# Moving the decode V-page loads behind the K-page loads in a DMA queue's order

## The chip, the cores and the metric

The kernel runs on one core of one Trainium2 chip. The metric is the device time of one execution in microseconds (us). Engines are named as in the profile: PE (TensorE, the matrix engine), PEld (its weight loads), DVE (VectorE), ACT (ScalarE), POOL (GpSimd) and SP (SyncE, which here only issues DMAs). Each engine works through its own instruction list in order; engines meet at semaphores.

## What is computed

One layer of a hybrid decoder over 1024 prompt tokens and, with the same weights, over 8 sample sequences of one new token each. Both read one input projection:

```python
h = modulate(rms_norm(x, lw['ln1_g']), sh1, sc1)
xr, gr, q, k, v, iq, ik, iw = jnp.split(h @ lw['w_in'], _split_points(), axis=-1)
xc, conv_new = causal_conv(xr, conv_buf, lw['conv_w'], lw['conv_b'])
hr, h_last = rg_lru(xc, h0, ...)                 # gated linear recurrence
out_a = jax.nn.gelu(gr) * hr
out_b = sparse_attend(q, iq, iw, pos, k_all, v_all, ik_all, k_pos, topk)
mix = jnp.concatenate([rms_norm(out_a, lw['gn_lru_g']), rms_norm(out_b, lw['gn_att_g'])], axis=-1) @ lw['w_out']
x = x + g1[:, None, :] * mix
...
ff = (jax.nn.silu(h2 @ lw['w_gate']) * (h2 @ lw['w_up'])) @ lw['w_down']
```

For the samples, the past keys and values come from a paged cache of 1024 positions for each sequence:

```python
past = (cache_k[l][page_table].reshape(dbsz, past_len, N_KV_HEADS, HEAD_DIM),
        cache_v[l][page_table].reshape(dbsz, past_len, N_KV_HEADS, HEAD_DIM), ...)
```

A page holds 128 positions of 2 heads of 64 values in float32, which is 64 KB. A sequence has 8 pages of K and 8 pages of V, so there are 64 K pages and 64 V pages in all.

## The kernel before

The whole layer is one hand-ordered program. Each engine's list is written out in its own function, and nothing is scheduled automatically, so the order in the code is the order on the engine.

**Stages.** Input projection, index scores and top-k selection come first, then the recurrence (four tiles of 128 channels, c = 0 to 3) together with the prompt's attention (16 groups, tile by KV head). The decode attention of the 8 samples comes next: for each sequence b, PE turns the 8 K pages (`turned_pages(b)`, L3374), ACT copies the turned keys out of PSUM (`page_keys_out(b)`, L1593 and L1596, the semaphore `s_dke`), and PE multiplies them by the queries (`decode_logits(b)`, L3380). Then the output projection runs as 24 groups, `out_group(g)` for g = 0 to 23 (L3427 to L3429: high part by high, low by high, high by low). The decode softmax and the product with the V pages (L3464) are placed between groups 1, 2 and 3. The feed-forward part follows and fills the second half of the time.

**Weights of the output projection.** Each group has a weight tile of 512 KB, `wraw`, in a ring of three (SP loads it, `load_out(g)`, issued at L757). ACT rounds it (`high(u)`, L1382, into `wH`), and POOL makes the remainder (`low(u)`, L1040, into `wL`). PE's `out_group(g)` waits for `wL`.

**ACT's order around the decode attention.** ACT executes its list strictly in this order (the three weight tiles are `U_OUT`, `U_OUT + 1` and `U_OUT + 2`):

```python
            page_keys_out(4)
            for n in range(LT):
                mix_high(1, n)
            high(U_OUT)
            ...
            page_keys_out(5)
            high(U_OUT + 1)
            page_keys_out(6)
```

What is left out copies `nr` (L1653, L1654). PE's `turned_pages(6)` begins with `pe.wait_ge(s_dke, 12)`, which `page_keys_out(5)` fulfils.

**SP's order.** SP issues nearly all DMAs. `pages(dst, name, ready, b)` loads one sequence's 8 pages: it reads 8 page numbers from `pt_sb` into registers (L792) and then issues 8 DMAs of 64 KB (L796). Such a call is called a batch below. Its waits are `s_lh` (c + 1 when recurrence tile c is done; DVE counts it after the `gel` product, L2332, and a drain, L2333), `s_kept` (the selected keys are marked), `s_dkt` (g + 1 when that many sequences' K pages are turned) and `s_hd`. The waits protect the places into which pages go: the buffers lie over the recurrence's arrays and the selection's scratch. Before the three `load_out` calls, SP's list holds these batches from the second recurrence tile on: K 2, V 5, K 0, V 0, K 4, K 5, V 1, V 6.

PE waits once for all 64 K pages, ahead of `turned_pages(0)`, and for each pair of V batches ahead of L3464.

Of the kernel before, what the change touches and what calls it, by code (L numbers as in the profile page):

```python
# [234 lines left out]
def build(nc, a, o):  # L235
    ctx = ExitStack()
    with ctx:
# [3 lines left out]
        def sem(name):  # L241
            return ctx.enter_context(nc.semaphore(name))
# [45 lines left out]
        def at(name, shape, off, dt=F32):  # L288
            return nc.alloc_sbuf_tensor_at(name, shape, dt, offset=off)
# [28 lines left out]
        C_OFF = (RP + 39328, Q5, Q5 + 16384, Q5)  # L318
        C_LEN = (KD * IQK * 4, 8192, 8192, 8192)
        craw = [at(f"craw{j}", [P, KD, w], C_OFF[j]) for j, (_, w) in enumerate(CHUNKS)]  # L320
        cL = [at(f"cL{j}", [P, KD, w], C_OFF[j], F32R) for j, (_, w) in enumerate(CHUNKS)]
        cH = [at(f"cH{j}", [P, KD, w], C_OFF[j] + C_LEN[j], F32R) for j, (_, w) in enumerate(CHUNKS)]

        score = at("score", [P, S_ALL], RP + 39328)
# [59 lines left out]
        kpg = [at(f"kpg{i}", [P, PG, P], RING + 4096 * slot) for i, slot in enumerate((2, 0, 1, 7, 3, 4, 5, 6))]  # L384
        vpg = [at(f"vpg{i}", [P, PG, P], off) for i, off in
               enumerate([Q5 + 8192, Q5 + 12288, IPG, IPG + 4096, Q5, Q5 + 4096, IPG + 8192, IPG + 12288])]
# [163 lines left out]
        s_ivp = [sem(f"index_then_v_pages_loaded{i}") for i in range(NPAIR)]  # L550
        s_pg = sem("k_pages_loaded")
# [128 lines left out]
        def _(sp):  # L680
# [110 lines left out]
            def pages(dst, name, ready, b):  # L791
                _, page = nc.values_load_multi_w_load_instructions(pt_sb[0:1, b * PG:(b + 1) * PG],  # L792
                                                                   engines=[mybir.EngineType.SP],
                                                                   min_val=0, max_val=NPOOL - 1)
                for g in range(PG):
                    sp.dma_start(dst[b][:, g, :],  # L796
                                 a[name][0][bass.ds(page[g], 1)].rearrange("a s k d -> (a s) (k d)")
                                 ).then_inc(ready, 16)
# [8 lines left out]
            sp.wait_ge(s_gx, 9)  # L807
            for b in (6, 3):
                pages(kpg, "cache_k", s_pg, b)
            for c, (key, value) in enumerate(((1, 4), (2, 5), (0, 0))):  # L810
                sp.wait_ge(s_lh, c + 1)
                pages(kpg, "cache_k", s_pg, key)
                pages(vpg, "cache_v", s_ivp[value // 2], value)
            sp.wait_ge(s_lh, LT)
            for b in (4, 5):
                pages(kpg, "cache_k", s_pg, b)
            pages(vpg, "cache_v", s_ivp[0], 1)
            sp.wait_ge(s_kept, NSEL)
            pages(vpg, "cache_v", s_ivp[3], 6)

            def load_out(g):
                n = g % KD
                load_unit(U_OUT + g, out_src[:, :, n * P:(n + 1) * P])

            for g in range(SLOTS):
                sp.wait_ge(s_dkt, g + 1)
                load_out(g)
            pages(vpg, "cache_v", s_ivp[3], 7)
            sp.wait_ge(s_hd, NG)
            sp.dma_start(xT[:, 0:3, :], spill[:, 0:3, :]).then_inc(s_spill, 16)  # L830
            for b in range(2, 4):
# [68 lines left out]
            for v in range(NST):  # L900
                if v + 2 < NST:
                    load_pair(v + 2)
                b = v // 4
# [2791 lines left out]
```

## Time and profile before

| | us |
|---|---|
| median of 3 runs | 1293.5 (1293.41 to 1293.68) |
| the profiled execution, whole | 1293.68 |
| its span, first to last instruction | 1291.7 |
| PE busy | 1255.1 (97%) |
| DVE, ACT, POOL busy | 850.6, 669.5, 742.2 |
| mean granted TensorE clock | 0.995 of full |

The busy times are read as shares of the span: PE works nearly all the time, and the other engines have room on the average. The granted clock is that of PE, as a share of 2.4 GHz. The part that bears on this change is the stretch from 420 us to 530 us, in which SP issues the K and V pages and the first weight tiles of the output projection.

### The profile page before, as it was taken

The numbers are of one execution on the slowest core, as the hardware profiler recorded it, in microseconds if no ns is written. First come the engines' busy times: TensorE is split into PE (matmuls) and PEld (weight loads), VectorE is DVE, ScalarE is ACT, GpSimd is POOL, SyncE is SP. The second block draws the span as 40 slices with busy tenths as digits, with TensorE's granted clock in tenths as the row PEclk, the third lists the DMA queues.
The fourth block names the chain that finished last, engine by engine and source line by source line (L and its number), as shares of the span: only waits on it lengthen the run. The fifth ranks groups of instructions, "written<-read, shape, count | busy, mean of one in ns | idle before, by whom it ended". The sixth has DMA issues, their size and how long they took to land.

```text
span 1291.7 us, 25303 instructions
## 1 busy us (share of the span) xinstructions
PE 1255.1 (97%) x9537; PEld 1153.1 (89%) x9537; DVE 850.6 (66%) x1595; ACT 669.5 (52%) x1151; POOL 742.2 (57%) x477
## 2 busy tenths in 40 slices
PE   6999999989799999999999999999999999999998
PEld 4777999878676667999999999999999999999998
DVE  6777889888688958568963554455545553644595
ACT  5657888968777766455343333333333336211115
POOL 2242448990332103555787787887878857765630
PEclk9999999999899999999999999999999999999999
DMA  9822116432101236655212353432534269999633
GB/s 351 286 71 72 50 41 210 158 131 82 50 1 34 65 108 202 205 167 162 94 67 66 103 193 132 165 131 102 195 131 165 99 232 319 339 340 339 240 128 132
DMA packets 128299, 198.86 MB, mean 154 GB/s; under 512 B 16840, under 2 KB 100112, under 8 KB 117681
## 3 DMA queue, kind: packets, MB, share of 16 engines
q1 hardware_dynamic: 128032, 193.01, 43.7%
q10 hardware_dynamic: 144, 4.23, 0.8%
q8 instruction: 76, 1.25, 0.4%
q14 instruction: 47, 0.38, 0.1%
HBM read 144.07 MB, written 53.18 MB: 153 GB/s over the span
## 4 chain that ended last, share of the span: by engine, by line
PE 80%; DVE 6%; POOLq 3%; POOL 2%; DVEq 2%; ACT 2%; SPq 1%; DMA 1%; issue 1%; ACTq 0%
PE ps L3563 31%; PE ps L3583 15%; PE ps L3247 2%; PE ps L3427 2%; PE ps L3261 2%; PE ps L3429 2%; PE ps L3428 2%; PE ps L3115 2%; PE ps L3117 2%; PE ps L3116 2%; PE ps L3236 1%; PE ps L3237 1%; DMA ada_part<-in_ada_w 1%; PE ps L3153 1%; PE ps L3146 1%
## 5 line engine op out<-in xcount | busy, mean ns | idle before, releaser
L3583 PE MATMUL ps<-input,down_H 128*128 128x258 f32 x1120 | 180.2, 283 | 1.5 <-DVE acc L2836 1.5
L3583 PEld LDWEIGHTS ps<-input,down_H 128*128 128x128 f32 x1120 | 153.9, 190 | 2.1 <-issue 1.1
L3563 PE MATMUL ps<-comb,opH 128*128 128x258 f32 x960 | 154.4, 283 | 0.0
L1197 POOL TENSOR_TENSOR opL<-wsum,opH 128x512 fp32r<-128x512 f32 x80 | 125.0, 1571 | 32.8 <-ACT opH L1736 29.4
L1736 ACT CAST opH<-wsum 128x512 fp32r<-128x512 f32 x80 | 49.6, 621 | 168.7 <-POOLq L1185 89.1
L3563 PEld LDWEIGHTS ps<-comb,opH 128*128 128x128 f32 x960 | 131.8, 189 | 0.0
L3563 PE MATMUL ps<-h2H,opH 128*128 128x258 f32 x640 | 129.0, 283 | 0.5 <-DVE h2L L2693 0.5
L3563 PE MATMUL ps<-h2H,opL 128*128 128x258 f32 x640 | 129.1, 283 | 0.0
L3563 PE MATMUL ps<-h2L,opH 128*128 128x258 f32 x640 | 128.6, 282 | 0.0
L1040 POOL TENSOR_TENSOR wL<-wraw,wH 128x1024 fp32r<-128x1024 f32 x28 | 69.3, 2475 | 86.6 <-ACT wH L1382 86.0
L2836 DVE TENSOR_TENSOR acc<-ps,acc 128x516 f32<-128x516 f32 x112 | 76.4, 694 | 61.4 <-PE ps L3583 60.9
L1389 ACT ACTIVATE junk<-score,keyX 128x896 bf16<-128x896 f32 (+2 forms) x96 | 106.0, 1106 | 20.6 <-DVE keyX L2207 15.4
L1197 POOL TENSOR_TENSOR opL<-raw,opH 128x512 fp32r<-128x512 f32 x60 | 94.7, 1578 | 33.6 <-ACT opH L1736 33.6
L3583 PE MATMUL ps<-input,down_L 128*128 128x258 f32 x560 | 112.8, 283 | 0.0
L2136 DVE TENSOR_SCALAR_CACHE_REDUCE junk<-score,keyX 128x384 bf16<-128x384 f32 (+5 forms) x138 | 106.3, 826 | 0.3
L3563 PEld LDWEIGHTS ps<-h2H,opH 128*128 128x128 f32 x640 | 99.2, 189 | 0.7 <-issue 0.7
L3563 PEld LDWEIGHTS ps<-h2L,opH 128*128 128x128 f32 x640 | 99.1, 190 | 0.0
L3563 PEld LDWEIGHTS ps<-h2H,opL 128*128 128x128 f32 x640 | 99.0, 189 | 0.0
L3563 PE MATMUL ps<-comb,opL 128*128 128x258 f32 x480 | 96.9, 283 | 0.0
L1146 POOL TENSOR_TENSOR inverse_diagonal<-consts,keyL 128x512 f32<-128x512 f32 x16 | 16.6, 1040 | 122.3 <-DVE attT L2371 79.4
L3583 PEld LDWEIGHTS ps<-input,down_L 128*128 128x128 f32 x560 | 86.7, 189 | 0.0
L2765 DVE TENSOR_TENSOR staged<-gf,staged 128x1032 fp32r<-128x1032 f32 x35 | 59.3, 1695 | 36.8 <-ACT staged L1768 36.7
(526 smaller groups left out, 3519.8 us busy)
## 6 DMA issues: line engine op xcount, KB each, us to landing
down_inputs<-staged SPq DMA_DIRECT2D x35, 1032.0 KB, 4.1
input<-down_inputs SPq DMA_DIRECT2D x35, 1032.0 KB, 7.1
adb<-in_ada_w SPq DMA_DIRECT2D x8, 2048.0 KB, 8.5
wraw<-in_w_out SPq DMA_DIRECT2D x24, 512.0 KB, 4.7
raw<-in_w_gate SPq DMA_DIRECT2D x10, 1024.0 KB, 6.6
raw<-in_w_up SPq DMA_DIRECT2D x10, 1024.0 KB, 5.4
down_block<-in_w_down SPq DMA_DIRECT2D x5, 2048.0 KB, 10.9
ada_part<-in_ada_w SPq DMA_DIRECT2D x3, 2048.0 KB, 15.0
```

The costliest lines, as they stand in the source:

```text
L1040: pool.tensor_tensor(lo[:], raw_[:], hi[:].bitcast(F32), ALU.subtract).then_inc(s_wL, 1)
L1197: pool.tensor_tensor(opL[g % OPS][:], operand(v, p), opH[g % OPS][:].bitcast(F32), ALU.subtract).then_inc(s_wL, 1)
L1389: ins = A(junk[0:m, off:off + w], score[0:m, off:off + w], ACT.Sign, scale=-1.0, bias=keyXs[r % 2][0:m, n:n + 1].bitcast(F32), accum_out=c ...
L1736: nc.scalar.copy(opH[g % OPS][:], operand(v, p)).then_inc(s_wH, 1)
L2136: V.tensor_scalar(junk[0:m, to:to + w], score[0:m, off:off + w], thr[0:m, n:n + 1].bitcast(F32), 0.0, op, ALU.add, accum_out=cnt[0:m, n:n ...
L2765: V.tensor_tensor(stg[n % 2][:, :, 1, :], down_input(b, p), stg[n % 2][:, :, 0, :].bitcast(F32), ALU.subtract).then_inc(s_aL, 1)
L2836: V.tensor_tensor(two(acc[p][:, m, :]), ps[:, 2 * m:2 * m + 2, 0:HC], two(acc[p][:, m, :]), ALU.add).then_inc(s_dne, 1)
L3115: mm(dst, act_h, cH[j][:, k, :], start=(k == 0), stop=False)
L3116: mm(dst, act_h, cL[j][:, k, :], start=False, stop=False)
L3117: ins = mm(dst, act_l, cH[j][:, k, :], start=False, stop=(k == KD - 1))
L3563: ins = mm(ps[:, sum_bank(v, p) + h, 0:HC], weight[s][:, k, :], token[:, k, h * HC:(h + 1) * HC], start=begins, stop=ends, skip_group_chec ...
L3583: ins = mm(ps[:, 2 * m + h, 0:HC], weight[:, f, cc], tok[:, f, part, h * HC:(h + 1) * HC], start=(f == 0 and weight is hi and part == 0), ...
```

## The change

Only the order in SP's list changes. The same 16 batches and the same weight loads are issued by the same engine into the same places, and every batch keeps a wait that covers its place.

```diff
-            for c, (key, value) in enumerate(((1, 4), (2, 5), (0, 0))):
+            for c, b in enumerate((1, 2, 0)):
                 sp.wait_ge(s_lh, c + 1)
-                pages(kpg, "cache_k", s_pg, key)
-                pages(vpg, "cache_v", s_ivp[value // 2], value)
+                pages(kpg, "cache_k", s_pg, b)
             sp.wait_ge(s_lh, LT)
             for b in (4, 5):
                 pages(kpg, "cache_k", s_pg, b)
-            pages(vpg, "cache_v", s_ivp[0], 1)
+            for b in range(2):
+                pages(vpg, "cache_v", s_ivp[b // 2], b)
             sp.wait_ge(s_kept, NSEL)
-            pages(vpg, "cache_v", s_ivp[3], 6)
+            for b in (6, 7, 4, 5):
+                pages(vpg, "cache_v", s_ivp[b // 2], b)
...
             for g in range(SLOTS):
                 sp.wait_ge(s_dkt, g + 1)
                 load_out(g)
-            pages(vpg, "cache_v", s_ivp[3], 7)
             sp.wait_ge(s_hd, NG)
```

After the change SP's list reads: (tile 0) K 1, (tile 1) K 2, (tile 2) K 0, (tile 3) K 4, K 5, V 0, V 1, (keys marked) V 6, V 7, V 4, V 5, then `load_out` 0, 1, 2, `xT`, V 2, V 3, `load_out` 3, 4, 5.

## Rows read from the trace of the kernel before

**Rows 1.** The page, part 4: the chain that ended last, by engine.

```profile
PE 80%; DVE 6%; POOLq 3%; POOL 2%; DVEq 2%; ACT 2%; SPq 1%; DMA 1%; issue 1%; ACTq 0%
```

**Rows 2.** Windows: us, busy PE, PEld, DVE, ACT, POOL, clock, DMA share, GB/s.

```profile
489.00:500.00 11.00, 11.00 (x49) 5.42 (x48) 9.51 (x12) 9.58 (x17) 5.96 (x3) 1.00 0.61 207
500.00:620.00 120.00, 120.00 (x875) 117.31 (x874) 84.35 (x153) 60.07 (x97) 60.97 (x26) 1.00 0.60 180
620.00:1291.70 671.70, 665.66 (x5484) 664.27 (x5482) 368.30 (x378) 234.78 (x366) 477.94 (x274) 1.00 0.49 177
```

**Rows 3.** Timeline of SP, 426 to 505 us: start, duration, issues.

```profile
426.24 3.95 SPq L796 DMA_DIRECT2D kpg<-in_cache_k  x8
...
454.09 11.01 SPq L796 DMA_DIRECT2D kpg<-in_cache_k  x16
467.89 10.68 SPq L796 DMA_DIRECT2D vpg<-in_cache_v  x16
478.68 2.38 SPq L757 DMA_DIRECT2D wraw<-in_w_out  x3
483.83 4.38 SPq L796 DMA_DIRECT2D vpg<-in_cache_v  x8
488.25 0.43 SPq L830 DMA_DIRECT2D xT<-x_feature_major  x1
491.45 10.66 SPq L796 DMA_DIRECT2D vpg<-in_cache_v  x16
502.16 2.75 SPq L757 DMA_DIRECT2D wraw<-in_w_out  x3
```

**Rows 4.** Line 792 on SP, from 400 us: min/median/max ns of one.

```profile
L792 SPq FUSED_REGOPS  x104: 147/147/155, 403.4 to 497.8; - x104
...
L792 SPq TENSOR_LOAD <-pt_sb x13: 521/522/530, 402.8 to 495.4; - x13
```

**Rows 5.** Waits of SP, 410 to 500 us: all there are.

```profile
SPq L792 <- DVEq L2333: 5.8, 1, 5.8
```

**Rows 6.** Timeline of DVE: the products that end recurrence tiles 1 to 3.

```profile
422.22 1.23 DVE L2332 TENSOR_TENSOR gel<-gel,xr 128x1032 f32<-128x1032 f32 x1
...
432.50 1.23 DVE L2332 TENSOR_TENSOR gel<-gel,xr 128x1032 f32<-128x1032 f32 x1
...
446.47 1.23 DVE L2332 TENSOR_TENSOR gel<-gel,xr 128x1032 f32<-128x1032 f32 x1
```

**Rows 7.** Timeline of ACT from 489 us.

```profile
489.08 1.04 ACT L1382 CAST wH<-wraw 128x1024 fp32r<-128x1024 f32 x1
...
491.25 1.01 ACT L1593 COPY kbT<-ps 128x1024 f32<-128x1024 f32 x1
492.16 0.19 ACT L1596 COPY kbT<-knew 128x1 f32<-128x1 f32 x1
```

**Rows 8.** Timeline of PE: pages of sequences 0 and 6, first V product.

```profile
469.75 1.09 PE L3374 MATMUL ps<-consts,kpg 128*128 128x128 f32 x8
...
492.41 1.09 PE L3374 MATMUL ps<-consts,kpg 128*128 128x128 f32 x8
...
514.34 1.95 PE L3464 MATMUL ps<-vpg,dpT 128*32 128x128 f32 x64
```

**Rows 9.** DMA issues at 502.1 to 502.4 us: the last number is us to landing.

```profile
wraw<-in_w_out SPq DMA_DIRECT2D x1, 512.0 KB, 4.6
```

**Rows 10.** Tile vpg: landing of the V pages' DMAs.

```profile
DMA to landing us min/median/max: 1.7/1.9/3.1
```

**Rows 11.** Windows with a lower granted clock, columns as in rows 2.

```profile
21.00:22.00 1.00, 0.03 (x1) 0.03 (x1) 0.93 (x4) 0.36 (x2) 0.00 (x0) 0.85 1.05 410
22.00:25.00 3.00, 3.00 (x4) 1.46 (x5) 1.98 (x6) 0.00 (x0) 0.00 (x0) 0.50 1.05 409
25.00:26.00 1.00, 1.00 (x7) 0.38 (x10) 1.00 (x3) 0.34 (x1) 0.00 (x0) 0.95 1.06 407
...
335.00:339.00 4.00, 3.50 (x16) 3.49 (x16) 1.14 (x6) 1.84 (x5) 2.05 (x3) 0.50 0.16 43
```

## The prediction

> **What bounds the kernel now.** I read the chain of waits first. It lies on PE for 80% of its length [rows 1]. Then I took windows from the decode attention to the end. PE is busy for all 11 us of 489 to 500 and all 120 us of 500 to 620, and for 665.66 of the 671.70 us after that [rows 2]. So from 489 us on hardly anything can swallow a delay of PE: what PE loses once, the end of the kernel loses too. The question is therefore whether PE's in-order list is held up, or let go earlier, at some place between 410 and 530 us.
>
> Next comes SP's timeline, since only SP's list changes. From 426.24 on SP issues K 2, V 5, K 0 and V 0 (8 DMAs each), K 4 and K 5 (the row of 16), V 1 and V 6 (the next row of 16), and then the three weight tiles from 478.68 [rows 3]. The waits of SP in 410 to 500 us hold a single row of 5.8 us, for tile 1 of the recurrence, before 426.24 [rows 5]. So after 426.24 SP is late for every condition it tests, and it is bound by its own issuing: 8 batches take 478.68 - 426.24 = 52.44 us, 7 steps from start to start of 6.9 us on the mean and about 4.1 us for the last one's issue. A batch is 3.95 us of DMA issue and some 2.8 us of getting page numbers, of which one table load of 0.52 us and 8 register operations of 0.147 us are visible [rows 3, 4].
>
> The reader should now see who waits at the far end. ACT starts the cast of the first weight tile at 489.08, and only afterwards copies out the keys of sequence 5, at 491.25, ending at 492.16 + 0.19 = 492.35 [rows 7]. PE needs that copy for the pages of sequence 6, which it begins at 492.41, that is 0.06 us later [rows 8]. This is a chain with no slack at all: weight tile 0, cast, keys of sequence 5, PE. Only the first link has slack now, because the tile is issued at 478.68 and, with the 4.6 us of the later tile [rows 9], lands at about 483.3, some 5.8 us before ACT wants it.
>
> **The change part by part.**
>
> *K 2, K 0, K 4, K 5 with no V between.* Recurrence tile 1 ends at 422.22 + 1.23 = 423.45, and the first DMA of K 2 follows at 426.24, which is 2.79 us after (the page numbers) [rows 3, 6]. This batch stands behind the same wait in both kernels, so it stays at 426.24 and ends at 430.2. Tile 2 ends at 432.50 + 1.23 = 433.73. SP now waits for it, and K 0 runs from 433.73 + 2.79 = 436.5 to 440.5. Tile 3 ends at 446.47 + 1.23 = 447.70. SP waits again, for 7.2 us, and K 4 starts at 450.5 instead of 454.09 [rows 3, 6]. So K 4 and K 5 come 3.6 us earlier. This is worth nothing: the last K page is issued today at 465.1 and takes 1.7 to 3.1 us if it lands as a V page does [rows 3, 10], while PE first turns pages at 469.75 [rows 8]. PE is busy with the prompt's attention until then, so this cover stays. The V batches that used the free time of SP are now behind it.
>
> *The batches that now stand before weight tile 0.* They are K 4, K 5, V 0, V 1, V 6, V 7, V 4 and V 5. These are 8 batches, none of which finds its condition open late (today SP already tests the marked keys ahead of V 6, at about 472, and the turned pages ahead of the tiles without a wait [rows 5], and it will come to both later). I price them with the 52.44 us which the 8 batches from 426.24 took, since that stretch includes the slow issues too [rows 3]. Weight tile 0 is issued at 450.5 + 52.4 = 502.9 instead of 478.68, so 24.2 us later. From the fastest batches (3.95 + 2.79 = 6.74 us from start to start, 7 of them, and 4.05 to the tile) it would be 501.7, and with the slow issue of 4.38 us in every batch 505.
>
> *The first stall.* Landing after 4.6 us puts tile 0 at 507.5 [rows 9]. The situation is the same as that of the row I take, a tile right behind page loads. ACT's cast moves from 489.08 to 507.5, by 18.4 us [rows 7]. Queued behind it on ACT are the copies of `nr`, the keys of sequences 5, 6 and 7 and the casts of the mixed heads. DVE waits for the `nr` copies, PE waits for the keys. PE finishes the logits of sequence 4 at 492.4 as today and then stands still until about 510.8. Nothing before that stall gives anything back, and PE's next work needs everything in the same order, so I take 18.4 us in full.
>
> *The clock.* PE's granted clock falls to 0.50, its lower level of 1.2 GHz, after much shorter pauses in this trace. In the window 21 to 22 PE is busy 0.03 us, and the clock is 0.85 there and 0.50 through 22 to 25, with PE busy all the time, before it is 0.95 in 25 to 26. It is 0.50 again in 335 to 339 with PE busy 3.50 us [rows 11]. Work done at half clock takes twice as long, so each of these cost about half of its busy time, 1.5 and 1.75 us. A stall of 18 us should bring the same fall, and PE comes back with dense work that sets the pace. I add 1.6 us, bounded below by 0 (the copies on ACT set the pace instead) and above by 3.5 (it lasts twice as long).
>
> *What is late next.* V 7 no longer stands between the tiles, which saves 488.25 - 481.06 = 7.19 us of SP (481.06 is the end of the three issues). Between tiles 0 and 3 SP needs 502.16 - 478.68 - 7.19 = 16.3 us [rows 3], so tile 3 is issued at 519.2, 17.0 us later than today. PE and ACT are 20 us later, so this tile costs nothing. Of the V pages, V 3 is last: issued until 518.8, landed by 521.9 even at 3.1 us [rows 3, 10], against a need of 514.34 + 20 = 534.3 [rows 8]. The `xT` load is 16 us later as well, less than its readers. The total DMA work is unchanged.
>
> **A rule against this sum.** The rows price a batch by SP's time: 8 x 64 KB in 6.9 us is 76 GB/s, while a window of this trace moved 409 GB/s [rows 3, 11]. At that rate a batch would be 1.28 us of transfer. The Trainium skill, "DMA: Bandwidth & Descriptors", section "Issuing engines are not separate DMA queues", says that the sequencer's time to start a DMA is usually small relative to the DMA itself. By that rule the order of the batches would hardly matter, tile 0 would land in time, and the sum would be 0. The trace does not agree for 64 KB pages. By the trace the sum is 20.0 us.
>
> **The sum.** 18.4 + 1.6 = 20.0 us. The profiled execution spans 1291.7 us and took 1293.68 as a whole, 0.2 us above the median of 1293.5. So I expect a span of 1311.7 and a median of 1313.5.
>
> **Rivals.**
>
> - *The stall without the clock's price.* The keys' copies on ACT and not PE could set the pace after the stall. For it: ACT is busy 9.58 of 11 us there [rows 2]. Against it: PE is busy 11.00 of 11. Time: 1293.5 + 18.4 = 1311.9.
> - *The second weight tile is late too.* ACT wants tile 1 about 3.2 us after tile 0. The `xT` load now follows the three tiles at once and not 7 us later, and the three share the queues. If tile 1 lands 2 to 4 us late, PE loses that again: 1315.5 to 1317.5. Against it: tile 1 is issued before `xT`, and ACT's need leaves it as much time as tile 0 had.
> - *No delay, since the transfers and not SP set the batches' time.* This is the mechanism of the rule above. It decides for "not slower" when 8 batches take under 489.08 - 4.6 - 450.5 = 34 us instead of 52.4, that is under 4.3 us from start to start. This is just above the bare issue time of 3.95 us, so the page numbers would have to be fetched during the issues. If so, the time is 1293.5. Against it: the single engine list, and the gap of 2.8 us even where nothing is waited for.
> - *Faster, since the K pages bound the decode attention.* If the 469.75 of the first turned pages hung on the last K page, all of it would start up to 3.6 us earlier: 1289.9, provided the weight tile is hidden by the previous mechanism. Against it: the last K page lands at least 1.5 us before PE turns to it.
>
> **How the numbers follow.** The forecast has 0.75 (range 1311 to 1316), the stall without clock loss 0.08, the late second tile 0.12, no delay 0.03, faster 0.02. The uncertain terms are the issue time of tile 0 (501.7 to 505, so -1.2 to +2.1), its landing (half a microsecond either way) and the clock (0 to 3.5). Together they give 1310 to 1318, which takes in the two neighbouring rivals. A measurement of this kernel can tell about 0.2% (2.6 us) from no change. Slower by more than that has 0.95, within it 0.03, faster 0.02.
>
> **What would show it.** In the changed kernel ACT's cast L1382 waits some 18 us for `wraw`, at 489 us. PE waits as long for the keys' copy L1593 or L1596 before its L3374, at 492.4. The first three weight tiles are issued at about 503. The granted clock is 0.50 in the 3 us or so around 511. SP waits twice more for L2333, 3.5 and 7.2 us. From 515 us on everything stands 20 us later and has the same lengths. I am wrong if SP issues tile 0 before 485, if PE has its pause elsewhere (at the first turned pages, or at the V products), or if the wait is there and the end moves by much less.

## The result, and the profile after

The changed kernel takes 1315.68 us as median of 4 runs (1315.45 to 1318.39), the kernel before 1293.45 beside it: ratio 1.0177, interval 1.016 to 1.0195, so it is 22 us slower. The profiled execution of the changed kernel took 1317.77 us and spans 1315.7. The lists of PE, ACT, DVE and POOL are the same in both kernels; only SP's order differs.

The waits of the changed kernel show where the time went. First SP's own, in 410 to 520 us: engine and line, what it waited for, us in total, times, the longest.

```profile
SPq L792 <- DVEq L2333: 23.0, 3, 13.0
```

SP now waits three times for a recurrence tile, 23.0 us together, where it waited once for 5.8 [rows 5]. The wait of 5.8 us was there before the change; the V batches used to stand in the other 17. What this makes of SP's list is in its timeline (start, duration, issues):

```profile
451.59 12.94 SPq L796 DMA_DIRECT2D kpg<-in_cache_k  x16
...
467.32 39.21 SPq L796 DMA_DIRECT2D vpg<-in_cache_v  x48
...
506.63 2.67 SPq L757 DMA_DIRECT2D wraw<-in_w_out  x3
...
524.40 2.61 SPq L757 DMA_DIRECT2D wraw<-in_w_out  x3
```

Six V batches stand in one block of 39.21 us in front of the weight tiles. K 4 starts at 451.59 instead of 454.09, and the first three tiles at 506.63 instead of 478.68 [rows 3]. Next the waits of all engines in 465 to 620 us:

```profile
ACT wH L1382 <- DMA wraw<-in_w_out: 26.4, 4, 20.8
...
PE ps L3374 <- ACT kbT L1596: 20.9, 1, 20.9
```

In the second row `kbT` are the turned keys that ACT copies out for PE. These are two links of one chain: ACT waits 20.8 us for a weight tile, and PE waits 20.9 us for a copy that is queued behind it on ACT. ACT's timeline shows the queueing. In brackets stands the idle time before an instruction and what ended it.

```profile
511.11 1.04 ACT L1382 CAST wH<-wraw 128x1024 fp32r<-128x1024 f32 x1 [20.84 <-DMA wraw<-in_w_out]
...
513.28 1.01 ACT L1593 COPY kbT<-ps 128x1024 f32<-128x1024 f32 x1 [0.15 <-issue]
514.19 0.19 ACT L1596 COPY kbT<-knew 128x1 f32<-128x1 f32 x1
514.28 1.05 ACT L1382 CAST wH<-wraw 128x1024 fp32r<-128x1024 f32 x1
...
528.73 1.05 ACT L1382 CAST wH<-wraw 128x1024 fp32r<-128x1024 f32 x1 [0.78 <-DMA wraw<-in_w_out]
```

The keys of sequence 5 have nothing to do with the weight tile, and they wait for it all the same. In PE's timeline the pause stands at one place:

```profile
491.56 1.99 PE L3380 MATMUL ps<-kbT,qb 128*64 128x512 f32 x6
514.44 1.97 PE L3374 MATMUL ps<-consts,kpg 128*128 128x128 f32 x8 [20.88 <-ACT kbT L1596]
516.34 2.72 PE L3380 MATMUL ps<-kbT,qb 128*64 128x512 f32 x6
518.98 1.10 PE L3374 MATMUL ps<-consts,kpg 128*128 128x128 f32 x8
...
523.77 0.45 PE L3427 MATMUL ps<-mixH,wH 128*128 128x384 f32 x1
```

The same eight page products take 1.97 us behind the pause and 1.09 before [rows 8]. The windows say why (columns as in rows 2):

```profile
493.00:514.00 21.00, 0.56 (x4) 0.18 (x2) 0.81 (x1) 2.74 (x4) 1.76 (x1) 0.60 0.52 147
514.00:518.00 4.00, 3.56 (x11) 2.12 (x12) 4.00 (x3) 2.90 (x7) 2.92 (x2) 0.52 0.97 377
518.00:524.00 6.00, 6.00 (x26) 2.88 (x25) 2.89 (x7) 4.23 (x7) 0.93 (x1) 1.00 0.39 104
524.00:644.00 120.00, 119.93 (x872) 116.94 (x872) 86.37 (x153) 60.12 (x97) 60.74 (x26) 1.00 0.59 178
644.00:1315.00 671.00, 665.67 (x5484) 664.28 (x5482) 367.75 (x378) 234.82 (x366) 477.44 (x274) 1.00 0.49 177
```

The granted clock is 0.52, so about its lower level of 1.2 GHz, in the first 4 us in which PE works again, and 1.00 from 518 on. Everything behind has the lengths of before: 120 us without a gap, then 665.67 us of PE in the last 671, against 665.66 in 671.70 [rows 2].

The 24.0 us by which the span grew can be laid out from start to end of the trace:

| part | us | from |
|---|---|---|
| there before any moved batch mattered | 1.1 | PE's logits of sequence 4 at 491.56 and 490.47; the last recurrence product at 447.57 and 446.47 [rows 6] |
| PE's pause | 20.9 | 20.88 before L3374 |
| lower clock | 1.6 | from there to output group 0: 523.77 - 514.44 = 9.33, before 500.13 - 492.41 = 7.72 |
| from output group 0 to the end | 0.4 | 791.93 and 791.57 |

The first line is there before the moved batches can matter, and I take it as scatter between executions. To keep it out of what follows I count each profiled run from R, the start of the last recurrence product (446.47 before). Before, the span ends at R + 845.2. "Cost" below is by how much a kernel's R-to-end is longer than that: 1315.7 - 447.57 - 845.2 = 22.9 us for the changed kernel.

### The profile page after: what moved, and what is told of

It reads as the page before. It is cut to its first block, busy times and chain, and to the rows that moved or that the text cites. A ratio compares the mean times of both kernels' runs of the same rounds, so it can differ in the third digit from the quotient of the medians.

```text
span 1315.7 us, 25303 instructions
## 1 busy us (share of the span) xinstructions
PE 1259.1 (96%) x9537; PEld 1156.0 (88%) x9537; DVE 852.2 (65%) x1595; ACT 670.1 (51%) x1151; POOL 740.5 (56%) x477
## 4 chain that ended last, share of the span: by engine, by line
PE 70%; DVE 8%; SPq 5%; ACT 4%; POOLq 3%; issue 3%; DVEq 2%; POOL 2%; DMA 1%; ACTq 1%
PE ps L3563 30%; PE ps L3583 14%; SPq L796 2%; PE ps L3427 2%; ACT junk L1389 2%; PE ps L3429 2%; PE ps L3428 2%; PE ps L3247 2%; PE ps L3261 2%; PE ps L3236 1%; PE ps L3237 1%; SPq L792 1%; DMA ada_part<-in_ada_w 1%; DVE junk L2136 1%; PE ps L3153 1%
## 5 line engine op out<-in xcount | busy, mean ns | idle before, releaser
L1389 ACT ACTIVATE junk<-score,keyX 128x896 bf16<-128x896 f32 (+2 forms) x96 | 106.0, 1106 | 20.6 <-DVE keyX L2207 15.6
```

Source lines behind the costliest of these rows:

```text
L1389: ins = A(junk[0:m, off:off + w], score[0:m, off:off + w], ACT.Sign, scale=-1.0, bias=keyXs[r % 2][0:m, n:n + 1].bitcast(F32), accum_out=c ...
```

## The experiments

"Changed kernel" is the one of the diff above; each edit is made to it or to the kernel before, as said. SP's waits, the place of PE's pause and R come from each run's own trace. The table gives medians in us with the kernel before beside them, and then what the profiled run has: the cost, and how much later than before, counted from R, weight tiles 0 and 3 are issued (before: R + 32.2 and R + 55.7).

| kernel | us | before | ratio, interval | cost | tile 0 | tile 3 |
|---|---|---|---|---|---|---|
| changed kernel | 1315.68 | 1293.45 | 1.0177 [1.0160, 1.0195] | 22.9 | 26.9 | 21.1 |
| v7_behind_tiles | 1315.79 | 1294.04 | 1.0168 [1.0151, 1.0185] | 19.9 | 19.7 | 20.4 |
| v4_in_the_first_gap | 1311.43 | 1294.04 | 1.0129 [1.0112, 1.0146] | 15.7 | 19.0 | 13.3 |
| casts_behind_keys | 1315.80 | 1294.04 | 1.0166 [1.0148, 1.0184] | 22.4 | 26.6 | 21.7 |
| half_v_bytes | 1317.10 | 1294.04 | 1.0172 [1.0153, 1.0190] | 22.7 | 25.8 | 19.9 |
| before_with_v7_ahead | 1295.41 | 1294.83 | 1.0001 [0.9992, 1.0011] | 1.4 | 7.3 | 1.5 |
| pause_filled | 1328.89 | 1294.83 | 1.0262 [1.0245, 1.0279] | 33.8 | 26.0 | 21.0 |
| pause_filled_44 | 1315.26 | 1295.17 | 1.0155 [1.0141, 1.0169] | 20.1 | 25.3 | 20.6 |
| page_numbers_kept | 1310.50 | 1294.83 | 1.0111 [1.0094, 1.0128] | 17.3 | 19.4 | 13.9 |
| tiles_before_v6 | 1314.60 | 1294.83 | 1.0145 [1.0124, 1.0166] | 19.3 | -2.8 | 19.4 |
| only_v0_moved | 1301.74 | 1295.17 | 1.0047 [1.0033, 1.0061] | 5.8 | 5.0 | 6.2 |
| v0_moved_cast3_later | 1297.11 | 1294.93 | 1.0016 [1.0005, 1.0026] | 4.3 | 4.8 | 4.6 |
| all_casts_later | 1310.86 | 1294.93 | 1.0118 [1.0101, 1.0134] | 16.6 | 25.2 | 20.7 |

The cost is that of one profiled execution. The distance of the two medians is another measure of the same thing, and lies up to 2.1 us beside it: 22.2 us for the changed kernel (cost 22.9), 21.8 for v7_behind_tiles (19.9), 17.4 for v4_in_the_first_gap (15.7), 15.7 for page_numbers_kept (17.3), 2.2 for v0_moved_cast3_later (4.3). A gain of 3 us or less between two costs is therefore not always borne out by the medians. Where nothing holds PE, its starts counted from R agree between the traces within 0.1 us, so a pause and its place can be read more finely than the end.

My theory: SP is bound by its own issuing, and the lateness of weight tile 0 reaches PE through ACT's in-order list. The rivals: the transfers' bytes set the time of the batches; PE's pause hangs on something else than the tile.

### Is it the tile, through ACT? before_with_v7_ahead, v4_in_the_first_gap

The smallest test is V 7 alone, put ahead of the tiles in the kernel before, which should use up tile 0's slack and hardly more.

```
             pages(vpg, "cache_v", s_ivp[3], 6)
+            pages(vpg, "cache_v", s_ivp[3], 7)
...
                 load_out(g)
-            pages(vpg, "cache_v", s_ivp[3], 7)
```

> The kernel before with one part of the change alone: V 7 is issued behind V 6, ahead of the weight tiles. Theory A: tile 0 is issued 6.9 us later and lands 1.1 to 1.5 us after ACT wants it, since it had some 5.8 us in hand. The time is 1294.6 to 1295.0. Rival D (each batch ahead of the tiles costs its whole time): 1300.4. Nothing to see (1293.5) if the landing is quicker than 4.6 us.

The timelines of SP and of ACT, and then PE's wait:

```profile
486.72 2.59 SPq L757 DMA_DIRECT2D wraw<-in_w_out  x3
...
491.20 1.05 ACT L1382 CAST wH<-wraw 128x1024 fp32r<-128x1024 f32 x1 [1.24 <-DMA wraw<-in_w_out]
```

```profile
PE ps L3374 <- ACT kbT L1596: 1.3, 1, 1.3
```

The tile comes 7.3 us later, and of this 1.2 to 1.3 us reach ACT and PE: the slack of tile 0 is 6.0 us, where the prediction had 5.8. The medians do not tell 1.3 us from nothing.

In the other direction, V 4 is put back in the first free time of SP, ahead of the wait for tile 1:

```
                 pages(kpg, "cache_k", s_pg, b)
+                if c == 0:
+                    pages(vpg, "cache_v", s_ivp[2], 4)
...
-            for b in (6, 7, 4, 5):
+            for b in (6, 7, 5):
```

> The changed kernel with V 4 put back between K 1 and K 2, where SP of the changed kernel waits 13.0 us for recurrence tile 1. Theory A: a batch of 6.7 to 6.9 us fits into the wait whole, so everything behind it is issued that much earlier: tile 0 and PE's pause by 6.8 us, 1308.9. Tile 3 is also 6.8 us earlier. Theory B: 1314.4, as above. If the end moved less than in the run with V 7 behind the tiles, the time waited for the recurrence would not be what the change lost.

SP's waits and PE's wait:

```profile
SPq L792 <- DVEq L2335: 16.8, 3, 6.9
...
PE ps L3376 <- ACT kbT L1598: 11.3, 1, 11.3
```

One batch fills 6.2 us of SP's 23.0 us of waiting and gives 7.2 us of the cost back (22.9 - 15.7; by the distances of the medians it is 4.8), where 6.8 were expected. PE's pause stays where it was and is shorter. A batch is worth about what it takes SP, when it finds SP idle. The 6.0 us of slack return here: tile 0 is 19.0 us late, which leaves 13.0, and PE's pause of 11.3 comes after 1.7 us that PE had already lost (the clock at 482 us, last section). The same difference gives 20.9 for the changed kernel (pause 20.9), 19.8 for half_v_bytes (19.6) and 13.4 for page_numbers_kept (13.3).

### SP's issuing or the bytes? half_v_bytes, page_numbers_kept

The first halves the bytes of every V page and leaves the number of DMAs alone; it leaves out the second KV head's values (the first head's are used for both).

```
+                w = P if name == "cache_k" else P // 2
...
-                    sp.dma_start(dst[b][:, g, :],
+                    sp.dma_start(dst[b][:, g, 0:w],
...
-                                 dpT[:, g * 64 + 8 * b:g * 64 + 8 * b + 32], vpg[b][:, g, :],
+                                 dpT[:, g * 64 + 8 * b:g * 64 + 8 * b + 32],
+                                 vpg[b][:, g, 0:P // 2].unsqueeze(1).to_broadcast([P, 2, P // 2]),
```

> The changed kernel with each V page's DMA cut to the values of one of the two heads (32 KB, the same 128 rows), and the V products read those values twice. It leaves out the second head's values. Theory A (a batch costs SP its issue and the page numbers, whatever the bytes): unchanged batches of 6.7 to 6.9 us, 1315.7, within 1 us. Theory B (the transfers set a batch's time): the six V batches before tile 0 take half, some 20 us are gained, and the time is near 1295.

The second leaves the bytes alone and keeps the page numbers of sequences 4 and 5 in registers from their K batch to their V batch:

```
-                _, page = nc.values_load_multi_w_load_instructions(pt_sb[0:1, b * PG:(b + 1) * PG],
+                _, page = kept[b] if b in kept else nc.values_load_multi_w_load_instructions(pt_sb[0:1, b * PG:(b + 1) * PG],
...
+                if b in (4, 5):
+                    kept[b] = None, page
```

> The changed kernel in which SP keeps the page numbers of sequences 4 and 5 in registers after K 4 and K 5 and does not read them again for V 4 and V 5. The DMAs are the same in number, bytes and order. Theory A: two gaps of 2.8 us go, so tile 0 comes 5.6 us earlier and the time is 1310.1. Theory B (transfers): 1315.7.

The block of V batches in SP's timeline of half_v_bytes:

```profile
466.76 38.75 SPq L797 DMA_DIRECT2D vpg<-in_cache_v  x48
```

and of page_numbers_kept, and behind it this kernel's wait of PE:

```profile
467.86 32.67 SPq L800 DMA_DIRECT2D vpg<-in_cache_v  x48
```

```profile
PE ps L3378 <- ACT kbT L1600: 13.3, 1, 13.3
```

Half the bytes leave the block at 38.75 us instead of 39.21, and even this is one slow DMA issue, near 482 us, that took 1.60 us in the changed kernel and 1.15 here. Two fetches of page numbers fewer make the block 32.67: V 4 and V 5 each start 2.7 to 2.9 us earlier after the batch ahead of them (4.04 and 3.79 us from start to start instead of 6.73 and 6.72), 5.6 us together, and the rest is mostly smaller slow issues. 5.6 us of the cost are gone too (6.6 by the medians). The prediction took this 2.8 us per batch from the gap in [rows 3, 4]. Half the bytes leave the number of rows in each DMA as it was, but page_numbers_kept changes nothing of the transfers at all, so the rival of the transfers has fallen with both.

### The clock: pause_filled, pause_filled_44

PE's pause is filled with products that add zeros. If the 9.33 us from the pause to output group 0 are the price of a lower clock, the 7.72 of before should come back.

```
+                if b == 6:
+                    zeros = qb[:].rearrange("p b k -> p (b k)")[:, 8:72].unsqueeze(1).to_broadcast([P, 4, 64])
+                    for _ in range(76):
+                        mm(ps[0:64, 0, 0:256], consts[:, C_ID:C_ID + 64], zeros, start=False, stop=False)
                 pe.wait_ge(s_dke, 2 * b)
```

> The changed kernel with 76 extra matmuls of 256 columns in PE's pause before the pages of sequence 6, which add zeros to the decode logits and end before the pause does. The loads and their order stay. If the slow matmuls after the pause are the price of the lowered clock (1.6 us in the profile: 9.33 us from the pause to output group 0 instead of 7.72), the clock stays at full and the time falls by about 1.6 us, to 1314.1. If ACT's copies set the pace there, or something else slows PE, the time stays at 1315.7. Should the extra matmuls take longer than the pause, the time rises.

The products took 33 us, longer than the pause, and so made the kernel slower (1328.89). Group 0 came 7.73 us after the pages all the same. A second run has 44 of them:

> As pause_filled, with 44 extra matmuls instead of 76. The 76 took 32.8 us (0.43 us each), longer than the pause of some 20.8 us, so the time rose although the matmuls behind them ran at full clock. 44 should take 19.0 us, end just before the keys of sequence 5 are copied, and leave a pause of 1 to 2 us. If the lowered clock is what costs 1.6 us behind the pause, PE needs 7.7 us from the pages of sequence 6 to output group 0 and not 9.3, and the end comes 1.6 us earlier than in the changed kernel, about 1314. If the clock costs nothing, the time stays at 1315.7.

PE's timeline and two windows of pause_filled_44:

```profile
513.01 1.09 PE L3374 MATMUL ps<-consts,kpg 128*128 128x128 f32 x8 [0.32 <-ACT kbT L1596]
...
520.74 0.44 PE L3431 MATMUL ps<-mixH,wH 128*128 128x384 f32 x1
```

```profile
493.00:513.00 20.00, 19.70 (x92) 12.16 (x90) 1.24 (x1) 3.17 (x6) 2.19 (x1) 1.00 0.53 152
513.00:521.00 8.00, 7.99 (x35) 4.12 (x36) 6.49 (x9) 6.73 (x11) 3.48 (x3) 1.00 0.61 215
```

With PE kept busy the clock is 1.00 throughout, the page products take 1.09 us, and group 0 comes after 520.74 - 513.01 = 7.73 us. So the lower clock costs 9.33 - 7.73 = 1.6 us, as forecast. The cost is 2.8 us lower than that of the changed kernel (2.1 by the distances of the medians); the other 1.2 us are SP's, whose tile 0 came 1.5 us earlier in this execution. The Trainium skill, "TensorE: Matmul & The Clock Gate", section "Part 1: The HAM clock gate", says that an idle TensorE is put back to 1.2 GHz and a busy one gets 2.4: at this pause the traces agree, 0.52 after an idle stretch and 1.00 with the stretch filled.

### Taking the pause away: v7_behind_tiles, casts_behind_keys, tiles_before_v6

Three edits loosen the chain at tile 0, each at another link. The first puts V 7 back behind the tiles:

```
-            for b in (6, 7, 4, 5):
+            for b in (6, 4, 5):
...
                 load_out(g)
+            pages(vpg, "cache_v", s_ivp[3], 7)
```

> The changed kernel with one batch put back: V 7 is issued behind the first three weight tiles again. Theory A (SP's own time sets when weight tile 0 comes, and ACT's ordered list hands that on to PE): tile 0 comes 6.7 to 6.9 us earlier, PE's pause before the pages of sequence 6 shrinks from 20.9 to about 14 us, and the time falls from 1315.7 to about 1308.9. The tile after next (tile 3) comes no earlier than in the changed kernel but stays hidden. Theory B (the bytes of the pages on the DMA queues set it, at some 400 GB/s): one batch of 512 KB is worth 1.3 us, 1314.4.

The second leaves SP alone and moves ACT's casts of tiles 0 to 2 behind the last keys:

```
-            high(U_OUT)
...
             page_keys_out(5)
-            high(U_OUT + 1)
             page_keys_out(6)
...
             for n in range(LT + 2, KD):
                 mix_high(0, n)
-            high(U_OUT + 2)
+            for u in range(3):
+                high(U_OUT + u)
```

> The changed kernel, SP as it is, with ACT's three casts of the first weight tiles moved behind the copy of the last keys and the casts of the mixed heads. Theory A (the pause comes from the cast's place in ACT's list): PE runs on through the pages of sequences 6 and 7 and stops only before output group 0, at about 501.3 us, until the cast (from 511.1) and POOL's remainder (2.7 us) are there at 514.9. The pause is 13.6 us instead of 20.9 and stands before L3427: 1308.4. Rival C (PE is held by something else that comes at that time, such as the V pages or the read of nr): the pause stays before L3374, 1315.7.

The third puts the tiles ahead of V 6, 7, 4 and 5:

```
-            sp.wait_ge(s_kept, NSEL)
-            for b in (6, 7, 4, 5):
-                pages(vpg, "cache_v", s_ivp[b // 2], b)
...
                 load_out(g)
+            sp.wait_ge(s_kept, NSEL)
+            for b in (6, 7, 4, 5):
+                pages(vpg, "cache_v", s_ivp[b // 2], b)
```

> The changed kernel with the first three weight tiles issued right behind V 1, ahead of V 6, 7, 4, 5. Theory A: tile 0 is issued near 478 us and no longer holds ACT, but SP's list is as long as before, so V 2, V 3 and tile 3 are issued near 515 to 523 us. PE pauses 8 to 10 us before the V products (from 514), and the late tile 3 holds ACT and through it DVE, which then holds output group 5: in all 14 to 16 us later than the kernel before, 1308 to 1310. If only the place of tiles 0 to 2 mattered, the time would be back at 1293.5.

All three gave back much less than I expected: 3.0, 0.5 and 3.6 us by the cost, and 0.5, 0.5 and 2.5 by the distances of the medians, where 6 to 8 us were expected. The waits show that the time only changed its place. In v7_behind_tiles:

```profile
PE ps L3375 <- ACT kbT L1597: 11.8, 1, 11.8
...
PE ps L3472 <- DVEq L2599: 2.7, 1, 2.7
```

In casts_behind_keys, where the pause before the keys is gone, the first output group waits for its weights instead, and ACT then waits for tile 3 (waits, then ACT's timeline):

```profile
PE ps L3426 <- POOL wL L1040: 11.6, 1, 11.6
...
PE ps L3470 <- DVEq L2597: 5.0, 1, 5.0
```

```profile
528.50 1.05 ACT L1382 CAST wH<-wraw 128x1024 fp32r<-128x1024 f32 x1 [11.40 <-DMA wraw<-in_w_out]
```

In tiles_before_v6, tile 0 is early, and the V pages and tile 3 are late (SP's timeline, then the waits):

```profile
477.46 2.49 SPq L757 DMA_DIRECT2D wraw<-in_w_out  x3
...
523.14 2.45 SPq L757 DMA_DIRECT2D wraw<-in_w_out  x3
```

```profile
PE ps L3464 <- DMA vpg<-in_cache_v: 7.3, 1, 7.3
...
PE ps L3471 <- DVEq L2598: 6.2, 1, 6.2
```

In each, PE pauses at the turning of the samples' attention results (`pvS`, which DVE copies out; L3470 to L3472). DVE comes late to it because it works on `mixL`, the remainder of the mixed heads (the two branches that go into the output projection), and this needs ACT's cast of them, `mixH`, which stands behind the cast of tile 3. So there is a second chain of the same kind: tile 3, cast, mixed heads of token chunk 1, DVE, PE. I had taken its slack for large enough.

### The second chain by itself: only_v0_moved, v0_moved_cast3_later, all_casts_later

V 0 alone moves, in the kernel before, from its place in the loop to behind K 5:

```
                 pages(kpg, "cache_k", s_pg, key)
-                pages(vpg, "cache_v", s_ivp[value // 2], value)
+                if value:
+                    pages(vpg, "cache_v", s_ivp[value // 2], value)
...
-            pages(vpg, "cache_v", s_ivp[0], 1)
+            for b in range(2):
+                pages(vpg, "cache_v", s_ivp[0], b)
+            sp.wait_ge(s_kept, NSEL)
             pages(vpg, "cache_v", s_ivp[3], 6)
```

> The kernel before with V 0 alone moved behind K 4 and K 5 (V 4 and V 5 stay in the free time, V 7 behind the tiles). Theory A: SP comes to the wait for recurrence tile 3 at the end of K 0 and loses about 3 us there. Tile 0 is issued 3.1 us later than before (its lead over ACT's cast shrinks from 5.8 to 2.7 us), so PE has no pause and the time is that of the kernel before, 1293.5, within 0.1%. If putting K pages ahead of V pages were harmful by itself, some of the 22 us would show.

This was wrong. It costs 5.8 us in the profiled run, and the ratio is 1.0047 [1.0033, 1.0061]. There is no pause at the keys of sequence 5. The timelines of SP, ACT, DVE and PE, in order of time:

```profile
507.53 2.73 SPq L757 DMA_DIRECT2D wraw<-in_w_out  x3
511.92 1.05 ACT L1384 CAST wH<-wraw 128x1024 fp32r<-128x1024 f32 x1 [8.41 <-DMA wraw<-in_w_out]
513.42 6.07 DVE L2505 TENSOR_TENSOR mixL<-attT,mixH 128x384 fp32r<-128x384 f32 x4 [3.72 <-ACT mixH L1613]
526.20 0.69 PE L3473 MATMUL ps<-consts,pvS 128*128 128x128 f32 x2 [4.08 <-DVEq L2600]
```

```profile
526.00:528.00 2.00, 1.80 (x7) 1.81 (x8) 1.40 (x4) 0.74 (x2) 0.00 (x0) 0.51 0.25 43
```

One batch put off, together with four slow page issues of 0.55 to 1.31 us between K 4 and tile 3 (the others take 0.333), makes tile 3 6.2 us late, ACT waits 8.41 us for it, and PE has lost 4.1 us there. The other 1.6 us of the cost come behind this pause, where the granted clock is low again (0.51 in 526 to 528 us, the window above). The kernel before has a wait for this tile too, in 500 to 520 us:

```profile
ACT wH L1382 <- DMA wraw<-in_w_out: 2.5, 1, 2.5
```

It ends in no pause of PE, but it says that ACT stands ready before the tile lands, so what tile 3 had as slack was small. Its size can be read from the four kernels in which PE pauses at `pvS`. Counted from R, PE goes on there 4.2 us later than before in only_v0_moved, 18.4 in v7_behind_tiles, 20.0 in casts_behind_keys and 17.3 in tiles_before_v6 (before: 522.77 - 446.47 = 76.3). Tile 3 is 6.2, 20.4, 21.7 and 19.4 us late in them. The difference is 1.7 to 2.1 us each time: about 2 us of slack.

The same kernel, with ACT's cast of tile 3 behind the mixed heads of chunk 1:

```
-            high(U_OUT + 3)
             for n in range(LT, KD):
                 mix_high(1, n)
+            high(U_OUT + 3)
```

> only_v0_moved with one more edit, on ACT: the cast of weight tile 3 stands behind the casts of the mixed heads of token chunk 1 and no longer ahead of them. In only_v0_moved that cast waited 8.4 us for its tile (2.5 us in the kernel before), and PE paused 4.1 us before L3471, whose input DVE makes behind those mixed heads. Theory A2 (a late tile 3 reaches PE through ACT's list, the mixed heads and DVE): the pause before L3471 goes, tile 3 itself is ready for output group 3 in time, and the time falls from 1301.7 to that of the kernel before, 1293.5 to 1295.5 as measured beside it. If the V pages or the order of the pages cost the 6.5 us, the time stays at 1301.

PE's wait at `pvS`:

```profile
PE ps L3473 <- DVEq L2600: 0.7, 1, 0.7
```

The pause of 4.1 us is 0.7, by an edit that touches nothing but the place of one cast: the second chain runs through ACT's order, as said. The median comes down from 1301.74 to 1297.11, with the kernel before at 1295.17 and 1294.93 beside them. It doesn't come down all the way, as I had expected: the ratio is still 1.0016 [1.0005, 1.0026]. Of the cost of 4.3 us in this execution, 1.7 are a fall of the clock near 484 us (last section), 0.7 are the rest of this pause, and 0.9 a wait for the weights of a later output group at 532.67 us. The remaining 1.0 us is not placed.

Last, both cast edits (casts_behind_keys and this one) on the changed kernel:

```
-            high(U_OUT)
...
-            high(U_OUT + 1)
...
-            high(U_OUT + 2)
+            for u in range(3):
+                high(U_OUT + u)
...
-            high(U_OUT + 3)
             for n in range(LT, KD):
                 mix_high(1, n)
+            high(U_OUT + 3)
```

> The changed kernel, SP as it is, with both edits on ACT: the casts of tiles 0 to 2 behind the last keys (as in casts_behind_keys), and the cast of tile 3 behind the mixed heads of chunk 1. casts_behind_keys gained nothing over the changed kernel: its pause before output group 0 was 11.6 us instead of 20.9, but a second pause of 5.0 us came at L3470. Theory A2: the second pause goes, output group 3 finds its tile just in time, and 7 to 10 us are gained: 1305 to 1308. If SP's lateness is paid in full whatever ACT's order, 1315.7.

Its waits of PE:

```profile
PE ps L3426 <- POOL wL L1040: 12.5, 2, 11.6
...
PE ps L3470 <- DVEq L2597: 1.3, 1, 1.3
```

It missed too, by 3 us: 1310.86, cost 16.6, against 22.4 for casts_behind_keys. PE's pause at `pvS` shrinks from 5.0 to 1.3 us, but the weights of the first group are needed by PE itself, and no order on ACT brings them earlier than SP issues them. My sum had also left out the low clock behind that first pause: PE is 11.7 us late at output group 0 and 13.8 at the first V product.

## Why the prediction was right, and where it was off

*The mechanism.* Right, and shown at each link: SP waits three times (23.0 us); a batch put back into its free time gave 7.2 us (v4_in_the_first_gap); the tile's slack is 6.0 us against 5.8 (before_with_v7_ahead); PE waits for the keys' copy at L3374; the rest of the kernel moves as a whole. K pages that come earlier won nothing: PE turns the first of them 23.3 us after R in both kernels. PE's work before its pause starts 1.1 us later than before, as does the recurrence.

*The step that was mis-sized* is "The batches that now stand before weight tile 0", priced at 52.44 us. They took 506.63 - 451.59 = 55.04. Counted from R, K 4 starts at 4.0, as forecast (450.5 - 446.47), and tile 0 at 59.1 and not 56.4. These 2.6 us are all but the whole miss of the pause: forecast 18.4, measured 20.9. They also lie outside the limits that the prediction gave this term (tile 0 at 501.7 to 505): 59.1 us after R would be 505.5 in the kernel before. By fast batches alone the term would have been 7 x 6.73 + 4.05 = 51.2 us. Of the other 3.8 us, slow DMA issues are 3.2. The stretch from which the price was taken was to include them, but it holds only one of 0.90 us, in K 0 (4.87 us instead of 3.95 [rows 3]), and the new stretch holds three. Over the 64 issues of each kind the page gives min/median/max ns, of K:

```profile
L796 SPq DMA_DIRECT2D kpg<-in_cache_k x64: 332/333/1823, 330.8 to 464.2; - x64
```

and of V:

```profile
L796 SPq DMA_DIRECT2D vpg<-in_cache_v x64: 332/333/1596, 467.3 to 524.0; - x64
```

In the changed kernel slow issues of 0.87, 0.77, 1.82 and 1.60 us stand at about 440, 452, 460 and 482 us. The first is in K 0, which SP's next wait covers; the other three stand before tile 0. They return in the same batches in casts_behind_keys (1.85 and 1.40 at 459 and 481 us) and in pause_filled. They are not chance, then. All twelve kernels that move V 0 have one in K 5, 13.2 to 14.1 us after R, and one in V 6, 34.6 to 36.4 us after R; before_with_v7_ahead has the second one 35.5 us after R in V 7 (0.72 us). Whether the batch or the time brings them these runs don't separate, and what makes them slow is open. The landing of tile 0, forecast at 4.6 us, took 4.5.

*The clock.* 1.6 us forecast, 1.6 measured (9.33 against 7.73 with the pause filled). The rival without it has fallen.

*The rule against the sum* (page "DMA: Bandwidth & Descriptors" of the Trainium skill, section "Issuing engines are not separate DMA queues"), by which an issue is small beside its DMA, does not hold for these pages of 64 KB: half the bytes changed the block of six batches by 0.5 us, two fetches of page numbers fewer by 6.5. The rival that it stood for has fallen, as has the late second tile: ACT's cast of tile 1, at 514.28, follows the copy without a wait.

*What is late next.* "This tile costs nothing", of tile 3, held in the changed kernel: ACT waited 0.78 us for it at 528.73, and PE did not wait. The tile came 21.1 us late, where the prediction had 17.0 (2.6 of the difference are tile 0's), and all else on PE and ACT some 22. But the reason given, that PE and ACT are 20 us later, makes tile 3 harmless only while tile 0 is as late. The step took no notice that ACT already waits for tile 3 in the kernel before (2.5 us) and that its cast stands ahead of the mixed heads. In the table, in the ten kernels that keep the place of this cast and have no pause filled beyond its length, the cost is within 3.4 us of the lateness of tile 3, wherever PE's pause is (6.2 and 5.8 in only_v0_moved, 19.4 and 19.3 in tiles_before_v6, 21.7 and 22.4 in casts_behind_keys). In the four kernels that pause at `pvS` this is a sum: the lateness of tile 3, less 2 us of slack, plus the 1.5 to 2.4 us that come behind the pause, where the clock is low. In the others, where the pause at tile 0 is the later one, the nearness says nothing of tile 3. That is also why removing the first pause won 0.5 to 3.6 us in three kernels for which I had written more, and why only_v0_moved was slower and not the same.

*The total.* The median of 1315.68 is 2.2 us above the forecast of 1313.5. Nearly all of that is the mis-sized term. No version here beats the kernel before: from the decode attention on PE had no pause that an order of SP's list could take away, and each order tried adds one or two.

## What to carry to other kernels

The queue here was bound by its issuing, and its price per batch did not change with half the bytes. The free time in which such a queue waits for something else is where batches cost nothing: before moving work behind a wait, add up what SP needs from the last wait to each transfer with a deadline. Follow a late transfer to everything that is queued behind its reader: here a cast for a later product held up keys and mixed heads that never touch the weights. And measure the slack at every later deadline of the same list, not only at the first, since a delay taken away at one comes back at the next.

## What the runs showed of the hardware that was not expected

The granted clock also fell with PE busy and no pause before it (PE is busy 1.91 of the 2.00 us of 478 to 480, and all of the rows below). In v7_behind_tiles, well before its pause, the windows read:

```profile
480.00:482.00 2.00, 2.00 (x20) 1.99 (x20) 1.37 (x3) 1.95 (x5) 0.00 (x0) 1.00 0.38 102
482.00:486.00 4.00, 4.00 (x11) 1.56 (x11) 3.69 (x8) 1.04 (x3) 0.00 (x0) 0.57 0.30 85
```

and the kernel before, in the same stretch of the same work:

```profile
482.00:486.00 4.00, 4.00 (x21) 2.36 (x22) 3.11 (x7) 1.98 (x5) 0.00 (x0) 1.00 1.11 277
```

PE's six logit products take 3.60 us there instead of 1.99. Five of the 14 profiles have this (v7_behind_tiles, v4_in_the_first_gap, casts_behind_keys, tiles_before_v6, v0_moved_cast3_later), at some 1.6 us each; the kernel before and the changed one don't. A fall after idleness, as at the pause, is no account of it. In four of the five a pause that ends with a transfer comes behind and swallows it; in v0_moved_cast3_later it stands in the cost of 4.3 us. What brings it is open. I suppose, without having shown it, that it is a part of the scatter of runs (1292.53 to 1298.26 for the kernel before over all jobs).

The slow issues of SP, 0.8 to 1.9 us instead of 0.333, are the other: they add 3.2 us to the 64 page issues ahead of tile 0 in the changed kernel. The one in K 0 went with its batch, from 3.3 us before R in the kernel before to 7.4 us before R in the changed one. Neither was tried by itself.
